# LayerNorm sums of a two-layer decoder trunk: from one sum per matmul pass to four column groups

### Which function is being tuned?

```python
def layernorm(x, g, b):
    xf = x.astype(jnp.float32)
    mu = jnp.mean(xf, axis=-1, keepdims=True)
    xc = xf - mu
    var = jnp.mean(xc * xc, axis=-1, keepdims=True)
    y = xc * lax.rsqrt(var + EPS) * g.astype(jnp.float32) + b.astype(jnp.float32)
    return y.astype(x.dtype)

def layer(...):
    h = rmsnorm(x, norm1_g)
    z = h @ w_in                                     # 1024 -> 5 x 1024
    ...
    a = za * jax.nn.sigmoid(zg)
    a, new_conv = causal_dwconv(a, prev_conv, conv_dw)   # width 31
    a = layernorm(a + conv_b, ln_g, ln_b)
    a = jax.nn.silu(a) @ w_conv_out
    p, new_pool = multiscale_pool(zp, prev_pool, pos0)
    ...                                              # p: a 256 x 256 map per channel group, a scale
    m = jax.nn.sigmoid(gate_a) * a + jax.nn.sigmoid(gate_b) * p
    x = x + m @ w_out
    ...                                              # gated ConvFFN, 1024 -> 2 x 2816 -> 1024
```

### What was edited?

All tiles' sums of a chunk are taken together, with a 128x32 part of the matrix. For tiles 0 and 1 the four sums (row and square of each) go to four 32-partition groups of bank 6; for tile 2 two sums go to two such groups of bank 7. Mean and root are taken once, on 64 partitions for two tiles. The resulting rows stand on 32 partitions and are copied to 128 by a DMA that reads them four times. All squares are made right after the convolution's output, and the hooks of statistics and applies are new. Two f32 buffers overlay the sample states, and the wait of `root` for the last tile's statistics is dropped.

```diff
+STAT_HOOKS = {2: (4, 5), 3: (4, 6)}
+APPLY_HOOKS = {2: (7, 8, 9, 10, 11, 12, 13, 14, 15, 16, 17, 18, 18, 19, 20, 21),
+               3: (8, 9, 11, 12, 13, 14, 15, 17, 18, 19, 20, 21, 23, 24, 25, 26, 27, 27, 28, 28, 29, 29, 30, 30)}
...
 def applied(G, h):
-    done = 0
-    for t in G.tiles:
-        first, rate = LN_PLAN[G.nt][t.idx][3:]
-        n = rate * max(0, h - first + 1)
-        if G.nt == 2 and h >= NCH * G.nt:
-            n += h - NCH * G.nt + 1
-        done += min(NCH, n)
-    return done
+    return sum(a <= h for a in APPLY_HOOKS[G.nt])
+
+def stat_parts(G):
+    return ((6, 64, 0, 510),) + (((7, 32, 512, G.tiles[2].n),) if G.nt > 2 else ())
...
-            def ln_sum(c, t):
-                i = (g, l, t.idx, c)
...
-                pe.wait_ge(S["cs"], (g, l, c, t.idx))
-                nc.tensor.matmul(K.bank[6][:, 0:t.n], lhsT=K.onesD[:, :], rhs=K.cs[:, c, t.lo:t.lo + t.n],
-                                 start=(c == 0), stop=(c == NCH - 1))
-                pe.wait_ge(S["lsq"], i)
-                nc.tensor.matmul(K.bank[7][:, 0:t.n], lhsT=K.onesD[:, :], rhs=(K.sq + K.sqx)[sq_slot(K, ("ln",) + i)][:, 0:t.n],
-                                 start=(c == 0), stop=(c == NCH - 1)).then_inc(S["ls"].hit(i), 1)
+            def ln_sums(c):
...
+                for t in G.tiles:
+                    pe.wait_ge(S["cs"], (g, l, c, t.idx))
+                    pe.wait_ge(S["lsq"], (g, l, t.idx, c))
+                for half in (0, 1):
+                    for t in G.tiles[:2]:
+                        src = K.cs[:, c, t.lo:t.lo + t.n] if half == 0 else (K.sq + K.sqx)[sq_slot(K, ("ln", g, l, t.idx, c))][:, 0:t.n]
+                        o = 64 * half + 32 * t.idx
+                        ins = nc.tensor.matmul(K.bank[6][o:o + 32, 0:t.n], lhsT=K.onesD[:, 0:32], rhs=src,
+                                               start=(c == 0), stop=(c == NCH - 1))
+                for t in G.tiles[2:]:
+                    for half in (0, 1):
...
+                        ins = nc.tensor.matmul(K.bank[7][64 * half:64 * half + 32, 0:t.n], lhsT=K.onesD[:, 0:32], rhs=src,
+                                               start=(c == 0), stop=(c == NCH - 1))
...
                 if u == 1:
-                    ln_sum(6, t0)
+                    ln_sums(6)
                 if u == 2:
                     conv(7)
                 if u == 4:
-                    ln_sum(7, t0)
-                for t2 in G.tiles[1:]:
-                    for c in range(NCH):
-                        if u == sum_hook(G, t2, c):
-                            ln_sum(c, t2)
...
@@ ScalarE, statistics
+                if h == STAT_HOOKS[G.nt][0]:
+                    act.wait_ge(S["ls"], (g, l, NCH - 1))
+                    for b, m, o, n in stat_parts(G):
+                        nc.scalar.activation(out=K.lns[64:64 + m, 1, o:o + n], in_=K.bank[b][0:m, 0:n], func=AF.Copy)
+                        nc.scalar.activation(out=K.lnv[64:64 + m, o:o + n], in_=K.bank[b][0:m, 0:n],
+                                             func=AF.Square).then_inc(S["lm2"].hit((g, l, b)), 1)
+                if h == STAT_HOOKS[G.nt][1]:
+                    act.wait_ge(S["lvar"], (g, l))
...
@@ VectorE, applies
-                dve.wait_ge(S["lna"], (g, l, t.idx))
+                dve.wait_ge(S[f"lnbc{t.idx}"], (g, l, 1))
...
-                nc.vector.tensor_tensor(out=u_[:, 0:t.n], in0=K.cs[:, c, t.lo:t.lo + t.n], in1=K.lnA[:, t.lo:t.lo + t.n],
+                nc.vector.tensor_tensor(out=u_[:, 0:t.n], in0=K.cs[:, c, t.lo:t.lo + t.n], in1=K.lnab[:, 0, t.lo:t.lo + t.n],
...
@@ SyncE
+def spread(rows):
+    return bass.AP(tensor=rows.tensor, offset=rows.offset, ap=[list(rows.ap[0]), [0, 4]] + [list(d) for d in rows.ap[1:]])
...
+            for t in G.tiles:
+                b, o = (6, 0) if t.idx < 2 else (7, 512)
+                p = 64 + 32 * (t.idx % 2)
+                sp.wait_ge(S["lna"], (g, l, b))
+                for k in (0, 1):
+                    nc.sync.dma_start(out=K.lnab[:, k, t.lo:t.lo + t.n],
+                                      in_=spread(K.lns[p:p + 32, k, o:o + t.n])).then_inc(S[f"lnbc{t.idx}"].hit((g, l, k)), 16)
```

More of the change, by code:

```diff
@@ L98 @@
         "sq sd sga cs zx sgb sgc lsq lm2 lln lsd av ag gl "
-        "rs hn fha fsa sha glu fhz fsz shz lvar lna lu lu2 cso et ps pb pm gat xo mask dcv vt1 vt gt1 gt hw hh am xd yf gam").split()
+        "rs lstat hn fha fsa sha glu fhz fsz shz lvar lna lu lu2 cso et ps pb pm gat xo mask dcv vt1 vt gt1 gt hw hh am xd yf gam").split()
 class P:
@@ L170, in __init__ @@
             self.pm = one.enter_context(nc.sbuf_tensor("pm", [128, NCH, MAXT], BF16))
-            self.sconv = one.enter_context(nc.sbuf_tensor("sconv", [128, NCH, NSEQ * 30], BF16))
-            self.spool = one.enter_context(nc.sbuf_tensor("spool", [128, NCH, NSEQ * 15], BF16))
             self.sqx = [one.enter_context(nc.sbuf_tensor(f"sqx{i}", [128, 512], BF16)) for i in range(2)]
+            with ExitStack() as states:
+                self.sconv = states.enter_context(nc.sbuf_tensor("sconv", [128, NCH, NSEQ * 30], BF16))
+                self.spool = states.enter_context(nc.sbuf_tensor("spool", [128, NCH, NSEQ * 15], BF16))
+            self.lnv = one.enter_context(nc.sbuf_tensor("lnv", [128, 664], F32))
+            self.lns = one.enter_context(nc.sbuf_tensor("lns", [128, 2, 664], F32))
         self.act = sb("act", [128, NF, MAXT])
@@ L191, in __init__ @@
             self.shift.append(five.enter_context(nc.sbuf_tensor("shift1", [128, 4, awid], BF16)))
-        self.lnA = sb("lnA", [128, MAXT], F32)
-        self.lnB = sb("lnB", [128, MAXT], F32)
+        self.lnab = sb("lnab", [128, 2, MAXT], F32)
         self.lnrest = sb("lnrest", [128, 4 * awid - 4 * MAXT])
@@ L207, in __init__ @@
         dma = lambda n: Sig(es.enter_context(nc.semaphore(n)), n, was.get(n), 16)
-        for n in [f"wload{i}" for i in range(NSLOT)] + [f"xpart{t}{k}" for t in range(2) for k in range(4)] + ["pin", "rin0", "rin1", "rina", "xin0", "xin1", "xin2", "yout0", "yout1", "yout2", "yold0", "yold1", "xnew0", "xnew1", "cin0", "cin1", "fin0", "fin1", "pout0", "pout1", "xain", "stin", "sfin", "mout", "fout", "scopy"]:
+        for n in [f"wload{i}" for i in range(NSLOT)] + [f"xpart{t}{k}" for t in range(2) for k in range(4)] + ["pin", "rin0", "rin1", "rina", "xin0", "xin1", "xin2", "yout0", "yout1", "yout2", "yold0", "yold1", "xnew0", "xnew1", "cin0", "cin1", "fin0", "fin1", "pout0", "pout1", "xain", "stin", "sfin", "lnbc0", "lnbc1", "lnbc2", "mout", "fout", "scopy"]:
             self.s[n] = dma(n)
@@ L344, in down_units @@
     return [(d, t) for d in range(n) for t in G.tiles] + [(d, t) for t in G.tiles for d in range(n, NCH)]
-LN_PLAN = {2: ((0, 8, 5, 6, 1), (3, 1, 12, 14, 1)),
-           3: ((0, 8, 5, 6, 1), (3, 1, 13, 14, 1), (15, 2, 22, 24, 2))}
+STAT_HOOKS = {2: (4, 5), 3: (4, 6)}
+APPLY_HOOKS = {2: (7, 8, 9, 10, 11, 12, 13, 14, 15, 16, 17, 18, 18, 19, 20, 21),
+               3: (8, 9, 11, 12, 13, 14, 15, 17, 18, 19, 20, 21, 23, 24, 25, 26, 27, 27, 28, 28, 29, 29, 30, 30)}
 AHEAD = 2
[L356 to L369, removed]
-def applied(G, h):
-    done = 0
-    for t in G.tiles:
-        first, rate = LN_PLAN[G.nt][t.idx][3:]
-        n = rate * max(0, h - first + 1)
-        if G.nt == 2 and h >= NCH * G.nt:
-            n += h - NCH * G.nt + 1
-        done += min(NCH, n)
-    return done
+def applied(G, h):
+    return sum(a <= h for a in APPLY_HOOKS[G.nt])
+def stat_parts(G):
+    return ((6, 64, 0, 510),) + (((7, 32, 512, G.tiles[2].n),) if G.nt > 2 else ())
 def ahead_unit(t):
@@ L518, in ln_sum @@
                     pe.wait_ge(*freed[7])
-                pe.wait_ge(S["cs"], (g, l, c, t.idx))
-                nc.tensor.matmul(K.bank[6][:, 0:t.n], lhsT=K.onesD[:, :], rhs=K.cs[:, c, t.lo:t.lo + t.n],
-                                 start=(c == 0), stop=(c == NCH - 1))
-                pe.wait_ge(S["lsq"], i)
-                nc.tensor.matmul(K.bank[7][:, 0:t.n], lhsT=K.onesD[:, :], rhs=(K.sq + K.sqx)[sq_slot(K, ("ln",) + i)][:, 0:t.n],
-                                 start=(c == 0), stop=(c == NCH - 1)).then_inc(S["ls"].hit(i), 1)
-                freed[6] = freed[7] = (S["lvar"], (g, l, t.idx))
+                for t in G.tiles:
[9 more added lines that the diff above has]
+                    for half in (0, 1):
+                        src = K.cs[:, c, t.lo:t.lo + t.n] if half == 0 else (K.sq + K.sqx)[sq_slot(K, ("ln", g, l, t.idx, c))][:, 0:t.n]
+                        ins = nc.tensor.matmul(K.bank[7][64 * half:64 * half + 32, 0:t.n], lhsT=K.onesD[:, 0:32], rhs=src,
+                                               start=(c == 0), stop=(c == NCH - 1))
+                ins.then_inc(S["ls"].hit((g, l, c)), 1)
+                freed[6] = freed[7] = (S["lvar"], (g, l))
             for c in range(2, NCH):
@@ L538, in pe_program @@
                 if c > 2:
-                    ln_sum(c - 3, t0)
+                    ln_sums(c - 3)
                 conv(c - 2)
```

(40 more changed lines are left out.)

### What does the profiler show before the change?

How to read it: one execution, slowest core, us unless ns; L and a number is a source line. 1 busy time by engine, 2 the same in 40 slices (tenths; PEclk the granted TensorE clock), 3 DMA queues, 4 the chain that set the end, 5 groups by cost and what they waited for, 6 DMA issues and landing times.

```text
span 2164.3 us, 39811 instructions; the slowest of 8 cores (2156.1 to 2164.3 us)
## 1 busy us (share of the span) xinstructions
PE 2081.5 (96%) x13440; PEld 1018.2 (47%) x13440; DVE 1265.9 (58%) x2360; ACT 899.9 (42%) x1775; POOL 392.7 (18%) x529
## 2 busy tenths in 40 slices
PE   5999999999999999998998999999989999999996
PEld 2444444444444444434554555555545545455553
DVE  3547487723637487724655558784156474688813
ACT  3236255512235255432337335553133472455512
POOL 1000034410000034400000003442000000144410
PEclk9999999999999999999999999999999999999998
DMA  7853544445654534456886333333377534243344
GB/s 146 188 103 71 81 75 79 76 71 112 159 104 72 91 72 79 77 128 123 200 188 146 78 51 68 69 70 75 57 159 163 124 65 79 40 72 66 57 84 91
DMA packets 81318, 211.44 MB, mean 98 GB/s; under 512 B 16256, under 2 KB 31360, under 8 KB 80768
## 3 DMA queue, kind: packets, MB, share of 16 engines
q0 software_dynamic: 38880, 133.71, 35.8%
q1 hardware_dynamic: 36352, 64.03, 11.4%
q10 hardware_dynamic: 5888, 11.16, 1.8%
HBM read 284.79 MB, written 16.78 MB: 139 GB/s over the span
## 4 chain that ended last, share of the span: by engine, by line
PE 90%; DMA 2%; ACT 2%; DVE 2%; issue 2%; ACTq 1%; DVEq 0%; POOL 0%; SPq 0%; POOLq 0%
PE bank L438 34%; PE bank L618 31%; PE bank L665 15%; PE bank L509 6%; PE bank L469 2%; PE bank L427 2%; ACTq L694 1%; DMA shift<-aext 1%; PE bank L520 1%; DMA spool<-state_pool 1%; PE bank L523 1%; DMA wslot<-w_in 0%; ACT sq L710 0%; DVE h L974 0%; ACT sg L741 0%
## 5 line engine op out<-in xcount | busy, mean ns | idle before, releaser
L618 PE MATMUL bank<-h,wslot 128*128 128x512 bf16 x2816 | 617.8, 379 | 5.1 <-DVE x L1256 4.6
L438 PE MATMUL bank<-h,wslot 128*128 128x510 bf16 (+1 forms) x2992 | 591.9, 351 | 11.2 <-DVE aext L1051 8.7
L618 PEld LDWEIGHTS bank<-h,wslot 128*128 128x128 bf16 x2816 | 271.8, 98 | 329.3 <-issue 8.6
L438 PEld LDWEIGHTS bank<-h,wslot 128*128 128x128 bf16 x2992 | 272.6, 98 | 303.8 <-issue 28.3
L1280 DVE SCALAR_TENSOR_TENSOR accg<-bank,fw,accg 128x510 f32<-128x510 f32 (+1 forms) x440 | 293.8, 668 | 102.1 <-ACT accg L926 102.0
L665 PE MATMUL bank<-act,wslot 128*128 128x510 bf16 (+1 forms) x1760 | 336.8, 348 | 0.0
L1365 POOL TENSOR_TENSOR act<-acc,gl 128x510 bf16<-128x510 f32 (+1 forms) x220 | 246.5, 1121 | 400.2 <-ACT gl L908 352.8
L1280 DVE SCALAR_TENSOR_TENSOR acc<-bank,fw,acc 128x510 f32<-128x510 f32 (+1 forms) x440 | 292.7, 665 | 11.7 <-ACT acc L926 11.4
L741 ACT ACTIVATE sg<-bank 128x510 f32<-128x510 f32 (+1 forms) x240 | 126.6, 533 | 322.4 <-PE bank L438 211.5
L710 ACT ACTIVATE sq<-x 128x510 bf16<-128x510 f32 (+1 forms) x184 | 100.1, 560 | 365.3 <-DVE x L1302 259.4
L665 PEld LDWEIGHTS bank<-act,wslot 128*128 128x128 bf16 x1760 | 160.7, 98 | 159.7
(11 more groups left out here) (96 smaller groups left out, 1566.9 us busy)
## 6 DMA issues: line engine op xcount, KB each, us to landing
wslot<-w_up POOLq DMA_DIRECT2D x88, 512.0 KB, 6.5
wslot<-w_in POOLq DMA_DIRECT2D x80, 512.0 KB, 7.5
shift<-aext SPq DMA_DIRECT2D x240, 105.1 KB, 2.3
wslot<-w_down POOLq DMA_DIRECT2D x32, 512.0 KB, 6.8
shift<-aext SPq DMA_DIRECT2D x240, 65.6 KB, 3.1
wslot<-w_conv_out POOLq DMA_DIRECT2D x16, 512.0 KB, 8.1
wslot<-w_out POOLq DMA_DIRECT2D x16, 512.0 KB, 7.1
wslot<-w_down POOLq DMA_DIRECT2D x16, 384.0 KB, 9.1
```

The costliest lines, as they stand in the source:

```text
L438: ins = nc.tensor.matmul(K.bank[b][:, 0:t.n], lhsT=w[:, kc, 128 * cc:128 * (cc + 1)], rhs=src[:, kc, t.lo:t.lo + t.n], start=(kc == 0), st ...
L618: return nc.tensor.matmul(K.bank[b][:, 0:2 + t.n if one else 10 * NWIN], lhsT=w[:, kc, 128 * cc:128 * (cc + 1)], rhs=rhs, start=(kc == 0), ...
```

### What were the times without the change?

| | |
|---|---|
| median of 3 runs | 2165.88 us |
| profiled execution | 2165.33 us |
| span of its slowest core | 2164.3 us |
| spans of all cores | 2156.1 to 2164.3 us |
| TensorE busy | 96%, 13440 matmuls |
| VectorE / ScalarE / GpSimd busy | 58% / 42% / 18% |
| granted TensorE clock, this core | 0.989 |
| TensorE on the chain that ended last | 90% |
| second apply pass (L1217), mean, 510 columns | 691 ns |
| DMA, mean | 98 GB/s |

### Faster or slower?

The edit hardly moved the run time (+0.45%).

| | before | after |
|---|---|---|
| median | 2165.88 us (7 runs) | 2177.91 us (7 runs) |
| ratio to before | | 1.0045, 95% interval 1.0031 to 1.006 |
| span of the slowest core, profiled execution | 2164.3 us | 2176.9 us |
| TensorE busy, that core | 2081.5 us | 2075.3 us |
| TensorE without a matmul (span less busy) | 82.8 us | 101.6 us |

The change costs 0.45%. Some executions of either kernel lay 6 to 12% higher, with one die or both at a lower clock; the medians hold all seven, while the ratio leaves those out and so is smaller than the quotient of the medians.

A forecast was written before the change was run, and what follows sets the result against it. The prediction took the core as bound by TensorE, busy 96% of the span, so column passes count: 2165.9 - 20.1 - 1.4 - 2.4 + 5 = 2147 us, range 2140 to 2161.

The forecast's parts named there:

- Step 1: LayerNorm sums on TensorE: four sums side by side take 7.4 us instead of 27.5, saving 20.1 us; small tile 1.4 us less.
- Step 2: DMA carrying LayerNorm rows to the applies: should land after some 3 us, like a 65.6 KB shift copy.
- Step 3: TensorE's added waits, at products and the last apply: all new waits together put at 5 us.
- The unit arithmetic: VectorE beside TensorE: 0.64 + 0.68 + 0.69 us of work per 2.15 us unit, so no catching up before the merges.
- the 7.2 us that the forecast started from: Product banks on TensorE: already wait 7.2 us for VectorE before the change and may wait some more.
- The wait at the last apply: Two-tile group, last apply one unit ahead of its matmul: about 1 us of wait in each of two layers.
- The waits for the statistics of the tile before: LayerNorm sums waiting for the previous tile's statistics: 2.4 us that go away.
- Step 4: TensorE's granted clock: taken as 0.99, with no term for a change of clock in the sum.
- The rival named in the prediction: VectorE waits for rows queued behind 512 KB loads; product banks full 8 to 9 us per pass; about 2175 us; no own chance.

### Why was the prediction wrong?

The forecast was 2147 us, a gain of 0.9%; measured were 2177.9 us, a loss of 0.45%.

**The main cause.** The LayerNorm's rows now reach the applies (the VectorE operations that scale and shift each chunk) by a DMA that spreads them from 32 to 128 partitions, and VectorE has to wait for it, 22.5 us in four waits of up to 7.8 us. It runs in order, so the pooled products behind the first apply come late, their banks stay full, and TensorE stops for them, 22.0 us instead of 9.2. Its clock then falls to the lower level for a few microseconds. With the rows' wait alone taken away (the applies read a buffer that was ready, all else kept, the DMA too) the kernel took 2147.4 us: 0.8% faster than before, where the change is 0.45% slower. The wait for the rows is worth 1.25% between these two ratios, some 27 us.

**Step 1, fewer passes of TensorE: right.** The forecast took 20.1 us for 510-column sums and 1.4 us for those of the small tile. TensorE's busy time on the slowest core was 2081.5 us before and 2060.4 us with the rows' wait taken away, 21.1 us less. The spacing of 0.215 us for a matmul that the sum used is right, though the two starts it was read from, 175.69 and 178.27 us, are those of two successive chunks and not of two sums of one. A set of four sums takes 0.22 us beside the convolution, as forecast (0.23), but 0.42 us alone between 128-column matmuls. The Trainium skill, "TensorEngine Tiling (Array Packing)", section "Key Properties", states that a change of tiling mode drains the engine; the 0.2 us more that such a set takes in this trace agree with it. If two of eight sets in each pass stand alone, that makes 24 x 0.22 + 8 x 0.42 = 8.6 us (an estimate) where 7.4 were forecast.

**Step 2, rows that land some 3 us after their issue: this is the step that failed.** It was sized by a copy of 65.6 KB. A DMA of one row moves 255 KB, four are issued one behind the other in 3.64 us, and two weight loads of 512 KB follow half a microsecond after the first: 9.4 us to landing. With these loads held back it was 5.0 us, so 4.4 us of the 9.4 are the loads' doing; two microseconds more than forecast remain without them. Whether the size or the issue one behind the other makes up these two isn't shown. Reading 64 partitions instead of 32 changed the 9.4 to 9.3 us, which is nothing. The trace of before could have warned: the same 65.6 KB issued by ScalarE took 8.1 us, and the 512 KB loads stood in the stretch into which the rows were put. The Trainium skill, "DMA: Bandwidth & Descriptors", section "Queues, rings and completion order", states that each DMA engine takes turns between the queues that have work for it, one packet at a time. Rows that slow down as soon as another queue's loads run beside them, and don't when the loads are held, agree with it: 9.4 against 5.0 us.

**Step 3, all new waits at 5 us: missed, as it rests on step 2.** The unit arithmetic behind it stands: VectorE has 2.0 us of work in a unit of 2.15 us, so a stand of 7 us is hardly made up. TensorE lost 12.8 us more to products; the 7.2 us that the forecast started from are those of one shape of matmul, all shapes together waited 9.2 us. The wait at the last apply, put at 1 us in each of the two-tile passes, was 2.45 us there and 1.0 us in each of the other two, 6.9 us in all. The waits for the statistics of the tile before, 2.4 us, did go. Together the idle time rose by 18.8 us, where the forecast's terms (+5 and -2.4) make 2.6.

**Step 4, missing in the sum: the clock.** The prediction took it as constant at 0.99. On the dies' medians it fell from about 0.990 to 0.984, and on the slowest core from 0.989 to 0.981. What that costs shows in TensorE's busy time, for the same matmuls: 2075.3 us on the slowest core, 2060.4 with the rows' wait taken away, so 14.9 us. On the other cores whose trace holds every matmul it was less: 2067.6 to 2073.1 us, against 2060.4 to 2062.9. Stop and fall stand together: in the 30 us with the 4.5 us stop the granted clock was 0.89, before the change and without the rows' wait it was 1.00 there. So on the slowest core the wait for the rows cost 15.6 us of standing (101.6 us idle against 86.0) and, in clock, nearly as much again.

The balance on the slowest cores: -21.1 us of passes, +18.8 us idle and +14.9 us at the lower clock give +12.6 us, by which the spans differ (2164.3 and 2176.9 us). Against the forecast of 18.9 us less, the passes miss by 0.4 us, the idle time by 16.2 and the clock by 14.9.

**The rival named in the prediction was the mechanism that came true**: VectorE standing in order for the rows beside 512 KB weight loads, priced at 2175 us with stops of 8 to 9 us in each of four passes. The stops were about half of that, 4.5 and 5.3 us in the two-tile passes and 5.2 and 4.1 us in the others, where before there were already 3.6, and the lower clock, which the rival left out too, made up for the rest; that its price came so near is in part luck. Its condition held only in part: the rows were issued ahead of the loads, and in the second group, with the first load some 4 us behind them, TensorE stopped as well. It was seen, but it had no chance of its own, and its price lay outside the stated range, which ended at 2161 us.

**Hooks.** With the applies started three units later the kernel took 2160.7 us, 0.2% faster than before: products came in time (4.7 us of waits), but the merges then waited 17.8 us for the last SiLUs. With the weight loads held back in the first group it took 2163.3 us, no different from before. Each repairs a part of the loss and neither reaches the 2147.4 us; the two together weren't tried.

### What carries over to other kernels?

A result that moves from an engine to a DMA pays the whole way from issue to landing, under the loads that run at that moment. Size it by a DMA of the same bytes in the same stretch of the trace, look at the slow rows of the same copy and not only at the fast ones (8.1 beside 3.1 us here), and look for what another queue issues right behind it. Before an engine that runs in order is made to wait, set the wait against its spare time in that stage: 2.0 us of work in units of 2.15 us leaves 0.15 us a unit to pay it back. And where TensorE bounds the kernel, a stop costs its own length and, in these traces, often a stretch at the lower clock behind it.

### What was unexpected in the hardware?

- The clock's reaction to one wait: after 4.46 us without a matmul, eight matmuls took 3.61 us in place of 1.89. The stop of 2.45 us at the last apply of the first pass was followed by eight matmuls in 2.91 us and a window at 0.94 with the change, and by 2.98 us and 0.94 with the rows' wait taken away; but without that wait the same 2.45 us in the second pass left the window at 1.00. A smaller sum of waits in other places (22.5 against 28.9 us, with the applies three units later) left the dies at 0.989 instead of about 0.984. What decides between the two isn't shown.
- Issuing the DMA of a row kept SyncE's queue for a median of 1138 ns, from 589 to 1637 ns; six of them in the second group took 7.28 us. With 64 source partitions read twice in place of 32 read four times the median was 721 ns, and the landing all the same 9.3 us.
- A set of four 32-column matmuls costs 0.42 us between 128-column ones and 0.22 us beside other 32-column ones.
